# A fourth seven-product step in five pairs of column blocks

## What was changed

`FRONT_S` gives step 5 as a fourth seven-product step to pairs 1, 2, 5, 10 and 11; the other pairs keep their steps. Forms are made for four steps instead of three, and take room that a smaller scratch for dynamic DMA leaves; the late forms' raw sums now lie in the place where `late_t_hi` is written, and ScalarE waits for the low part of the late forms before the first `late_t_hi`. A seven-product step that comes right behind another (`follows_s`) splits its weights before its sums, takes the products of plain weights first, and has its sums made a little later in VectorE's order. The rounding of the sums by ScalarE waits for the high passes of the seven-product step before and for its low part, where it waited for all its passes; VectorE's low part of the sums now waits for the latter.

```diff
-FRONT_S = (((2, 4, 6),) * 3 + ((4, 6),) + ((2, 4, 6),) * 2 + ((4, 6),) * 2 + ((2, 4, 6),) * 4 + ((4, 6),) * 4)
+MORE_S = (2, 4, 5, 6)
+FRONT_S = ((2, 4, 6),) + (MORE_S,) * 2 + ((4, 6), (2, 4, 6), MORE_S) + ((4, 6),) * 2 + ((2, 4, 6),) * 2 + (MORE_S,) * 2 + ((4, 6),) * 4
-FORM_STEPS_X = (2, 4, 6)
+FORM_STEPS_X = (2, 4, 6, 5)
+FORM_STEPS_Y = (4, 6)
...
-        late_form_raw = at("late_form_raw", [P, 3, 4, P], F32, R3 + 6144)
-        late_forms = (at("late_form_hi", [P, 3, 4, P], F32R, R3 + 18432),
-                      at("late_form_lo", [P, 3, 4, P], F32R, R3 + 24576))
+        late_form_raw = at("late_form_raw", [P, 4, 4, P], F32, R3 + 4096)
+        late_forms = (at("late_form_hi", [P, 4, 4, P], F32R, R3 + 18432),
+                      at("late_form_lo", [P, 4, 4, P], F32R, LATE_LO))
...
+        def follows_s(p, j):
+            return j in FRONT_S[p] and j - 1 in FRONT_S[p]
...
 # ScalarE, front_split
                     act.wait_ge(t_step, turns * T_STEPS + T_STEPS)
+                    if follows_s(p, j):
+                        split(Chunk(FRONT_AT[p] + j))
                     if turns > 0:
-                        act.wait_ge(lo_used, front_s_before(p, j).count(1))
+                        act.wait_ge(hi_used, front_s_before(p, j).count(1))
+                        act.wait_ge(t_lo_done, turns)
+                    if p == FRONT and j == FRONT_S[p][0]:
+                        act.wait_ge(x_form_lo_done, 2)
                     hi, _, raw = t_pair[p]
                     copy(hi[:], raw[:].rearrange("p u n -> p (u n)")).then_inc(t_hi_done, 1)
-                split(Chunk(FRONT_AT[p] + j))
+                if not follows_s(p, j):
+                    split(Chunk(FRONT_AT[p] + j))
...
 # VectorE, front_split
+                    if follows_s(p, j):
+                        split(Chunk(FRONT_AT[p] + j))
                     dve.wait_ge(t_hi_done, turns + 1)
+                    if turns > 0:
+                        dve.wait_ge(lo_used, front_s_before(p, j).count(1))
                     V.tensor_tensor(lo[:], raw[:].rearrange("p u n -> p (u n)"), hi[:].bitcast(F32),
                                     ALU.subtract).then_inc(t_lo_done, 1)
-                split(Chunk(FRONT_AT[p] + j))
+                if not follows_s(p, j):
+                    split(Chunk(FRONT_AT[p] + j))
...
 # VectorE, order of the steps
-                    if j > 0 and j + 2 in FRONT_S[p]:
+                    if j > 0 and j + 2 in FRONT_S[p] and not follows_s(p, j + 2):
                         front_sums(p, j + 2)
                     if j < 2 * BC - 1:
                         front_split(p, j + 1)
+                        if follows_s(p, j + 2):
+                            front_sums(p, j + 2)
...
 # TensorE, front_step
+                if follows_s(p, j):
+                    parts = sorted(parts, key=lambda part: part[2] >= 4)
                 begun = set()
                 for name, t, u in parts:
+                    if follows_s(p, j) and u >= 4:
+                        pe.wait_ge(t_hi_done, front_turns(p, j) + 1)
...
-    nc = bacc.Bacc("TRN2", target_bir_lowering=False, num_devices=1)
+    nc = bacc.Bacc("TRN2", target_bir_lowering=False, num_devices=1, dynamic_dma_scratch_size=1024)
```

More of the change, by code:

```diff
@@ L252, in hybrid_block @@
         t_raw_x = at("t_raw_x", [P, 3, COLS], F32, R2 + AT + 8192)
[L253 to L256, removed]
+        x_pick = at("x_pick", [P, 4, 2, SEQ], F32, R2 + AT + 8192)
+        x_form_raw = at("x_form_raw", [P, 4, 4, P], F32, R2 + 6144)
+        x_form_hi = at("x_form_hi", [P, 4, 4, P], F32R, R3 + AT)
+        x_form_lo = at("x_form_lo", [P, 4, 4, P], F32R, R3 + AT + 8192)
         c_x = at("c_x", [P, 2, RT, COLS], F32, Z + VX + 8192)
@@ L260, in hybrid_block @@
                   at("late_t_raw", [P, 3, COLS], F32, R3 + 12288))
-        late_pick = at("late_pick", [P, 3, 2, SEQ], F32, R3)
-        late_form_raw = at("late_form_raw", [P, 3, 4, P], F32, R3 + 6144)
-        late_forms = (at("late_form_hi", [P, 3, 4, P], F32R, R3 + 18432),
-                      at("late_form_lo", [P, 3, 4, P], F32R, R3 + 24576))
+        LATE_LO = Z + 2 * AT + 12288 + 2688
+        late_pick = at("late_pick", [P, 4, 2, SEQ], F32, LATE_LO)
+        late_form_raw = at("late_form_raw", [P, 4, 4, P], F32, R3 + 4096)
+        late_forms = (at("late_form_hi", [P, 4, 4, P], F32R, R3 + 18432),
+                      at("late_form_lo", [P, 4, 4, P], F32R, LATE_LO))
         cb2, cb3 = (at(n, [P, RT, COLS], F32, Z + VX + o) for n, o in (("cb2", 16384), ("cb3", 20480)))
@@ L325, in hybrid_block @@
         ss_y = at("ss_y", [P, RT, NB + 1], F32, s + 2592)
-        assert s + 2632 <= nc.sbuf_usable_end, (s + 2632, nc.sbuf_usable_end)
+        SPARE = s + 2688
+        assert SPARE == LATE_LO
+        assert SPARE + 8192 <= nc.sbuf_usable_end, (SPARE, nc.sbuf_usable_end)
         A_IN, WK, INT, EMC = 0, 2, 3, 4
@@ L610, in late_x_forms @@
                 steps = lambda t: t[:].bitcast(F32).rearrange("p (g k) t -> p g k t", g=4)[:, 1:4, 0:2, :]
-                nc.gpsimd.tensor_tensor(out=late_pick[:], in0=steps(xT_hi), in1=steps(xT_lo),
+                nc.gpsimd.tensor_tensor(out=late_pick[:, 0:3], in0=steps(xT_hi), in1=steps(xT_lo),
                                         op=ALU.add).then_inc(late_form_step, 1)
-                pool.wait_ge(late_form_step, 1)
+                own = slice(2 * FORM_STEPS_X[3], 2 * FORM_STEPS_X[3] + 2)
+                nc.gpsimd.tensor_tensor(out=late_pick[:, 3], in0=xT_hi[:, own, :].bitcast(F32),
+                                        in1=xT_lo[:, own, :].bitcast(F32), op=ALU.add).then_inc(late_form_step, 1)
+                pool.wait_ge(late_form_step, 2)
                 for n in range(2):
@@ L617, in late_x_forms @@
                                             op=ALU.subtract).then_inc(late_form_step, 1)
-                pool.wait_ge(late_form_step, 3)
+                pool.wait_ge(late_form_step, 4)
                 nc.gpsimd.tensor_tensor(out=late_form_raw[:, :, 2, :], in0=late_form_raw[:, :, 1, :],
                                         in1=late_pick[:, :, 0, 0:P], op=ALU.subtract).then_inc(late_form_step, 1)
-                pool.wait_ge(late_form_step, 4)
+                pool.wait_ge(late_form_step, 5)
                 nc.gpsimd.tensor_tensor(out=late_form_raw[:, :, 3, :], in0=late_form_raw[:, :, 2, :],
@@ L916, in _ @@
                         act.wait_ge(h_squared, RT * H)
-                        act.wait_ge(late_form_step, 5)
+                        act.wait_ge(late_form_step, 6)
                         copy(late_forms[0][:], late_form_raw[:]).then_inc(x_form_hi_done, 1)
@@ L1249, in x_forms @@
                 dve.wait_ge(x_lo_done, KC)
-                V.tensor_tensor(x_pick[:], steps(xT_hi).bitcast(F32), steps(xT_lo).bitcast(F32),
+                own = slice(2 * FORM_STEPS_X[3], 2 * FORM_STEPS_X[3] + 2)
+                V.tensor_tensor(x_pick[:, 0:3], steps(xT_hi).bitcast(F32), steps(xT_lo).bitcast(F32),
                                 ALU.add).then_inc(x_picked, 1)
-                dve.wait_ge(x_picked, 1)
+                V.tensor_tensor(x_pick[:, 3], xT_hi[:, own, :].bitcast(F32), xT_lo[:, own, :].bitcast(F32),
+                                ALU.add).then_inc(x_picked, 1)
+                dve.wait_ge(x_picked, 2)
                 V.tensor_tensor(x_form_raw[:, :, 0:2, :], x_pick[:, :, 0, :].rearrange("p g (a t) -> p g a t", a=2),
@@ L1523, in _ @@
                         taps_times(TURNS - 1, (1,))
-                    elif j > 0 and j + 2 in FRONT_S[p]:
+                    elif j > 0 and j + 2 in FRONT_S[p] and not follows_s(p, j + 2):
                         front_sums(p, j + 2)
@@ L1940, in tile @@
                     n = ("D1", "S1", "S2", "S4").index(name)
-                    return form_pair[p][part][:, FORM_STEPS_X.index(j) - (p >= GATED), n, :]
+                    return form_pair[p][part][:, (FORM_STEPS_Y if p >= GATED else FORM_STEPS_X).index(j), n, :]
                 def moving(half, u):
@@ L1950, in front_step @@
                     pe.wait_ge(x_form_lo_done, 1 if p < FRONT else 2 if p < GATED else 3 + (p - GATED) // 2)
-                    pe.wait_ge(t_hi_done, front_turns(p, j) + 1)
+                    if not follows_s(p, j):
+                        pe.wait_ge(t_hi_done, front_turns(p, j) + 1)
+                if follows_s(p, j):
+                    parts = sorted(parts, key=lambda part: part[2] >= 4)
                 begun = set()
                 for name, t, u in parts:
+                    if follows_s(p, j) and u >= 4:
+                        pe.wait_ge(t_hi_done, front_turns(p, j) + 1)
                     begins = name not in begun and j == (s_steps[0] if name in EXTRA else 0)
@@ L1960, in front_step @@
                 for n, (name, t, u) in enumerate(parts):
+                    if follows_s(p, j) and u >= 4:
+                        pe.wait_ge(t_lo_done, front_turns(p, j) + 1)
```

## What the kernel has to compute

```python
h = rmsnorm(x, norm_mix)                       # 256 x 2048
proj = h @ w_in                                # q k v o | gates | cb cc cx | ga gb
q, k, v, o_pre, i_pre, f_pre, cb, cc, cx, ga, gb = split_columns(proj)
hm = mlstm_chunkwise(q, k, v, i_pre + b_igate, f_pre + b_fgate)
hm = sigmoid(o_pre) * rmsnorm_per_head(hm) * mh_norm
y_a = hm @ w_branch_a
u = causal_depthwise_conv(cc * cx, conv_w)
y_b = (cb * u) @ w_branch_b
x = x + (sigmoid(ga) * y_a + sigmoid(gb) * y_b) @ w_out
hf = rmsnorm(x, norm_ffn)
x = x + (silu(hf @ w_gate) * (hf @ w_up)) @ w_down
return rmsnorm(x, norm_final)
```

## The kernel as it stood

| what | value |
|---|---|
| time, median of 3 runs | 1690.48 us (1690.17 to 1690.86) |
| profiled execution, span | 1688.5 us |
| TensorE busy (PE) | 1675.3 us, 99%, 7524 matmuls and transposes |
| VectorE busy (DVE) | 1442.3 us, 85% |
| ScalarE busy (ACT) | 917.1 us, 54% |
| GpSimd busy (POOL) | 71.0 us, 4% |
| chain that ended last | PE 92%, DVE 4%, issue 2% |
| waits of TensorE, all listed | 1.7, 1.1, 0.6, 0.5, 0.4 and 0.2 us |

### Its profile

One profiled execution on the slowest core, in us unless ns is written; L12 is line 12 of the kernel. 1 busy time (PEld: TensorE's weight loads), 2 busy tenths in 40 slices (PEclk: granted clock), 3 DMA queues, 4 the chain that ended last, 5 costly groups with the idle time before them and its releaser, 6 DMA issues.

```text
span 1688.5 us, 19898 instructions
## 1 busy us (share of the span) xinstructions
PE 1675.3 (99%) x7524; PEld 1384.7 (82%) x7524; DVE 1442.3 (85%) x1270; ACT 917.1 (54%) x795; POOL 71.0 (4%) x66
## 2 busy tenths in 40 slices
PE   9999999999999999999999999999999999999997
PEld 8888888888888888888888887888888888888886
DVE  5988557688899998888987499999999999898987
ACT  6655444455545555555544456565656555655554
POOL 1000111300000000000000010000000000230000
PEclk9999999999999999999999999999999999999999
DMA  9455555556577555555556556555555556566653
GB/s 375 159 217 200 174 184 184 185 186 240 199 212 241 214 199 200 201 198 197 198 182 220 183 181 210 199 199 199 199 199 200 200 202 201 193 202 221 224 191 108
DMA packets 124496, 340.88 MB, mean 202 GB/s; under 512 B 7436, under 2 KB 7564, under 8 KB 123784
## 3 DMA queue, kind: packets, MB, share of 16 engines
q1 hardware_dynamic: 122592, 334.68, 57.9%
q10 hardware_dynamic: 1832, 5.22, 1.1%
HBM read 333.60 MB, written 2.10 MB: 199 GB/s over the span
## 4 chain that ended last, share of the span: by engine, by line
PE 92%; DVE 4%; issue 2%; ACTq 0%; DMA 0%; ACT 0%; POOL 0%; POOLq 0%; DVEq 0%
PE ps L1956 12%; PE ps L1957 12%; PE ps L1963 12%; PE ps L2259 8%; PE ps L2261 8%; PE ps L2265 8%; PE ps L2342 4%; PE ps L2343 4%; PE ps L2347 4%; PE ps L1884 4%; PE ps L1885 4%; PE ps L1893 4%; DVE w_lo L1140 1%; PE ps L1984 1%; PE ps L1985 1%
## 5 line engine op out<-in xcount | busy, mean ns | idle before, releaser
L1140 DVE TENSOR_TENSOR w_lo<-w_raw,w_hi 128x2048 fp32r<-128x2048 f32 x307 | 706.6, 2304 | 75.0 <-ACT w_hi L658 67.1
L658 ACT ACTIVATE w_hi<-w_raw 128x2048 fp32r<-128x2048 f32 (+1 forms) x311 | 588.2, 1896 | 327.1 <-issue 115.4
L1956 PE MATMUL ps<-w_hi,xT_hi 128*128 128x512 f32 x570 | 222.3, 390 | 0.5 <-DVE cb L1308 0.5
L1957 PE MATMUL ps<-w_hi,xT_lo 128*128 128x512 f32 x570 | 221.8, 389 | 0.0
L658 ACT ACTIVATE t_hi<-t_raw 128x1536 fp32r<-128x1536 f32 x55 | 81.9, 1489 | 127.2 <-PE ps L2265 87.1
L1963 PE MATMUL ps<-w_lo,xT_hi 128*128 128x512 f32 x570 | 150.5, 390 | 0.0
L2259 PE MATMUL ps<-w_hi,fT_hi 128*128 128x512 f32 x356 | 140.8, 396 | 1.8 <-DVE w_lo L1140 1.1
L2261 PE MATMUL ps<-w_hi,fT_lo 128*128 128x512 f32 x356 | 138.8, 390 | 0.0
L1956 PEld LDWEIGHTS ps<-w_hi,xT_hi 128*128 128x128 f32 x570 | 107.0, 188 | 23.3 <-DVE cb L1308 0.9
L1963 PEld LDWEIGHTS ps<-w_lo,xT_hi 128*128 128x128 f32 x570 | 106.8, 188 | 23.1 <-DVE w_lo L1140 0.8
L1957 PEld LDWEIGHTS ps<-w_hi,xT_lo 128*128 128x128 f32 x570 | 107.0, 188 | 22.1
(11 more groups left out here) (450 smaller groups left out, 3096.0 us busy)
## 6 DMA issues: line engine op xcount, KB each, us to landing
w_raw<-in_w_in SPq DMA_DIRECT2D x126, 1024.0 KB, 4.8
w_raw<-in_w_gate SPq DMA_DIRECT2D x88, 512.0 KB, 3.6
w_raw<-in_w_up SPq DMA_DIRECT2D x88, 512.0 KB, 4.4
w_raw<-in_w_down SPq DMA_DIRECT2D x44, 1024.0 KB, 5.1
w_raw<-in_w_branch_b SPq DMA_DIRECT2D x16, 1024.0 KB, 5.1
w_raw<-in_w_branch_a SPq DMA_DIRECT2D x16, 1024.0 KB, 5.1
w_raw<-in_w_out SPq DMA_DIRECT2D x16, 1024.0 KB, 5.2
late<-nat ACTq DMA_DIRECT2D x6, 448.0 KB
```

Of the source, the lines that this page charges most:

```text
L658: copy = lambda o, i, **kw: nc.scalar.activation(o, i, ACT.Copy, **kw)
L1140: V.tensor_tensor(w_lo[:, chunk.split, :], w_raw[:, chunk.raw, :], w_hi[:, chunk.split, :].bitcast(F32), ALU.subtract).then_inc(lo_split, 1)
L1956: T.matmul(ps[:, banks[name], :], tile(0, t), moving(0, u), start=begins, stop=False)
L1957: last = T.matmul(ps[:, banks[name], :], tile(1, t), moving(0, u), start=False, stop=False)
```

## Measured

The edit cost 1.3% of the run time.

The changed kernel took 1713.08 us (median of 4, 1711.49 to 1714.90) against 1690.47 us before: ratio 1.0132, 95% interval 1.012 to 1.0144, so 22.6 us slower. The profiled execution spans 1709.7 us against 1688.5 us.

A forecast was written before the change was run, and what follows sets the result against it. TensorE was taken to bound the kernel where the change acts: 1690.48 us, minus 3.40 for dropped products, plus 3.0 for ScalarE's new wait, VectorE's waits taken as none, gave 1690.1 us, range 1687.9 to 1692.6.

The forecast's parts named there:

- the one on VectorE in the five pairs: VectorE's added 4.3 us per pair, about 41 us against the pair's new 40.8, expected to bring only small waits, taken as none.
- the new wait of ScalarE for the late forms' low part: First conv pair after the single-block turns, step 4: TensorE begins at about 362.6, 3.0 us late, with nothing given back.
- The saving: Each added step 5 drops one product, three matmuls, 0.68 us; all five lie on the path, so 3.40 us go.
- The way to slower that was named: VectorE's 3.17 us idle ahead of combinations can't be filled: five pairs need 43.0 us each, about 1701 us; slower: 0.21.

## Looking back

### Why the prediction was wrong

**The main cause.** The forecast was 1690.1 us and no change; 1713.08 us were measured. The step that failed is the one on VectorE in the five pairs: its added work of 4.3 us was counted against the time of the pair, about 41 us against 40.8 us, and found to fit with "only small waits, taken as none". The amount does fit, and better than was thought: the sum took 37 us of work in a pair, scaled up from a stretch of 40 us, where the pair's own 41.48 us hold 35.64 us, and the changed pair 2 holds 39.70 us. What was not followed is the order between engines. The sums of a seven-product step overwrite the first weight block of their chunk, so ScalarE can't round the weights before the sums are done; the forecast took VectorE to work a step ahead of TensorE and did not follow when these weights are ready. With steps 4, 5 and 6 in a row and one buffer for the sums, step 6's sums wait for the low part of step 5's, which stands in VectorE's queue behind step 5's low weights, which wait for ScalarE's rounding, which waits for step 5's sums. TensorE stood still at step 6 of each of the five pairs for 2.7 to 3.5 us, 14.4 us in all. With a second buffer for the sums, step 6's sums made right behind step 5's, and the same instructions the kernel took 1692.60 us: all five stalls were gone, and with them 20.5 of the 22.6 us that had been lost. Buffer and order were changed together. With only step 5's sums one place earlier the stalls fell to 1.8 to 1.9 us and the time to 1706.64 us.

The Trainium skill, page Perfetto Trace Analysis, section Optimization Strategy, says that the same gap repeating on the engine that should be saturated can mean too few buffers for the next tile. The trace agrees: 2.70, 2.69 and 2.70 us at the same step of three pairs, gone with one buffer more and the sums made earlier.

**The clock, not foreseen.** Behind three of the six stalls the granted clock fell from 2.4 GHz to 1.2 GHz for some of the following matmuls, which then started 0.43 us apart instead of 0.23 us. Of two pairs with the same stall of 2.70 us, the one with the drop took 45.55 us and the other 44.03 us, so a drop costs 1.5 us, 4.6 us for three. Four runs with mean clocks of 0.996, 0.995, 0.994 and 0.993 took 1711.49, 1712.27, 1713.89 and 1714.90 us: the spread of the changed kernel goes with the clock.

The Trainium skill, page TensorE: Matmul & The Clock Gate, section What's actually happening, says that the throttled clock is the default and activity releases it. The rows agree as far as the stalls come ahead of each drop, though not each stall brought one: behind 3.10 us in pair 3 the clock stayed up, and behind 2.91, 3.04 and 3.25 us at the same place in three other kernels it fell.

**Slower matmuls with the late forms, not foreseen.** The new place of the late forms' low part made the matmuls beside its weight loads take 396 to 397 ns instead of 389 ns, 0.053 us per seven-product step, 1.4 us for the 27 such steps of pairs 3 to 11. The forecast had no term for the move of buffers. With that place moved by 384 bytes their median was back at 389 ns, in one run.

**Pair 3, right in the stall.** The forecast said that the new wait of ScalarE for the late forms' low part holds pair 3's step 4 for 3.0 us, and that nothing behind it gives this back. The stall was 3.10 us, and 3.25 us with the old steps put back, when that kernel took 1696.10 us. With the weights split ahead of the sums there, it vanished. But part of the stall was given back: pairs 3 and 4 of the changed kernel are together 2.34 us longer, 1.2 us less than the stall and the slower matmuls come to. Part of this is a wait of 0.51 us for VectorE at the start of pair 4, which the kernel before has and the changed one has not.

**The saving, right.** Three matmuls of 0.227 us, 0.68 us per step, were forecast. Without stalls and with the moved place a pair that got the step fell from 41.48 to 40.80 us. With second buffer, reordered pair 3 and moved place the whole took 1688.48 us beside 1690.58 us before, in one run each, a gain of 2.1 of the 3.4 us. Of the 1.3 us that are missing the trace puts 0.85 us in pair 3, whose stretch is that much longer than before, with two waits of TensorE for VectorE's low weights of 0.20 and 0.34 us; matmuls start 0.59 and 0.73 us apart there instead of 0.23. The rest was not settled.

**The way to slower that was named** had a loss in the five pairs, 43.0 us each instead of 40.8 and 1701 us in all, from VectorE's idling ahead of the last combination of a pair, which was taken as one that couldn't be filled. The pairs were the right ones, but they took 44.0 to 46.2 us, and the mechanism was another: that idling shrank from 3.17 to 0.65 us once the chain was cut.

### What to carry to other kernels

Before adding work to an engine that has idle time, follow one item of it through the engines, with what each operation overwrites: an in-place result makes a reader of the old data wait too. A row of like steps needs a buffer for each step in flight, and a chain of queues through two engines costs its latency each time, not its share of busy time. A stall of TensorE costs more than its length if the clock falls behind it, and a new buffer's start can matter: here it did until it lay as the other tiles lie.

### What the runs showed of the hardware that was not expected

- The clock fell behind a TensorE stall of 2.70 us in one pair and stayed up behind the same stall in another. With step 5's sums made earlier, behind stalls of 1.83 us, it fell in one pair and stayed up in two.
- The late forms' low part first lay 128 bytes off the grid of 512 bytes, counted by the program's offsets from their high part, and the matmuls beside its loads took 396 to 397 ns; with the high part in that place and read in the low pass as well, the medians were 396 and 400 ns there. Moved by 384 bytes, so that both lie a multiple of 512 bytes apart, they took 389 ns. The load itself showed 188 ns in both. That it is this remainder, and not another property of the address, was tried with one shift only.
